# Norm steps spread between matmul groups in a diffusion backbone kernel

## The chip, the cores and the metric

One Trainium2 chip, all 8 cores, one program on each; core i works on batch i // 2 and one half of its sequence. The metric is device time in microseconds of the slowest core for one execution.

## The reference

Two layers of a backbone over latent tokens with a context prefix. Cut to what matters:

```python
for l in range(DEPTH):                       # DEPTH = 2
    h = h + 0.5 * mx[2] * swiglu(norm_modulate(h, norm_ffn1[l], mx[0], mx[1]), w_ffn1_in[l], w_ffn1_out[l])
    n = norm_modulate(h, norm_mix[l], mx[3], mx[4])
    h = h + mx[5] * mix_latent(n, kc, vc, ...)   # pooling mixer || windowed attention, then w_out
    h = h + 0.5 * mx[8] * swiglu(norm_modulate(h, norm_ffn2[l], mx[6], mx[7]), w_ffn2_in[l], w_ffn2_out[l])
return rmsnorm(h, norm_final)

def norm_modulate(x, g, shift, scale):       # x / sqrt(mean(x*x) + EPS) * g * (1 + scale) + shift
    return rmsnorm(x, g) * (1 + scale) + shift
```

The context tokens go through the same steps with their own modulation. D_MODEL is 1024, D_FF 2816, the sequence 4096, the context 256.

## The kernel before

The residual stream `hT` stays in SBUF in float32, 1024 features as 8 blocks of 128 partitions, by 2560 columns (tokens: latent, context, halo). Matmuls take bfloat16. A small scheduler (`Sched`) records operations in the order in which Python emits them; each engine runs its own operations strictly in that order, and the scheduler adds semaphore waits where an operation reads or writes a key that another wrote or read. So the order of emission is the order on each engine, and nothing reorders it later. All matmuls are recorded by `mm`: line 111 is the last one of a group, line 113 the others. All DMA starts are recorded by line 131.

A norm of a tile of n columns (`norm_mod`, which calls `rstd_of`) is: 8 squares on ScalarE (line 345), into a ring of 4 buffers; after each, one matmul with a matrix of ones on TensorE, which sums over the partitions into the PSUM tile `pss`; a square root on ScalarE (349) and a reciprocal on VectorE (351) into the one buffer `rstd`; then for each of the 8 blocks a multiply (365, VectorE, or GpSimd in the attention stage) into one of two `tmp` buffers and a scaled write on ScalarE (368) into the bfloat16 tile that the matmuls read. Where the tile crosses from latent to context columns, each block needs two or three of those multiply and write pairs (`colset_ranges`).

Four stages use it:

- FFN (`ffn`): columns in two segments of 1280, 1152 or 1024, each cut into subtiles of at most 512. For a segment: 22 blocks of the gate and up matmuls (411 to 417), then the out stage: for each of 8 output blocks d the weight load `wo` (POOL queue), and for each subtile 22 matmuls into one of two `py` tiles and the residual update `resid` on VectorE (378). After each d from 1 on, one whole norm of a subtile of the next segment is emitted (423 to 438).
- Pool part of `mix`: tiles of 512 columns, two buffers `nbuf`. The next tile's whole norm is emitted first, then this tile's up to 4 groups of 8 matmuls (487) into two `pa` tiles, evacuated by ScalarE (468) and VectorE (470) in turn.
- KV part: the next tile's whole norm first, then cos and sin loads (SP queue), two K groups of 16 matmuls each followed by three VectorE operations for the rotation (538, 540, 542), and up to 4 V groups of 8 matmuls of 128 columns, copied by ScalarE (550) out of two `py` tiles.
- Attention part: per tile the Q projection, the score and value blocks, then the next tile's norm with its multiplies on GpSimd, then `emit_wout`: 8 groups of 8 matmuls with `resid` on VectorE.

Of the kernel before, what the change touches and what calls it, by code (L numbers as in the profile page):

```python
# [11 lines left out]
D = 1024  # L12
# [166 lines left out]
def build(upto="final", dump=False):  # L179
# [3 lines left out]
    with es:  # L183
# [152 lines left out]
        def hkeys(k, c0, n):  # L336
            return [("h", k, b) for b in range(c0 // 128, (c0 + n + 127) // 128)]
# [3 lines left out]
        def rstd_of(c0, n):  # L341
            for k in range(8):
                si = cnt["sq"] % NSQ
                cnt["sq"] += 1
                S.op("act", lambda e, k=k, si=si: e.activation(sqr[si][:, 0:n], hT[:, k, c0:c0 + n], AF.Square),  # L345
                     reads=hkeys(k, c0, n), writes=[("sq", si)])
                S.mm(pss[:, 0:n], [(ones, sqr[si][:, 0:n])], reads=[("ones",), ("sq", si)],
                     writes=[("pss",)] if k in (0, 7) else [], start=(k == 0), stop=(k == 7))
            S.op("act", lambda e: e.activation(rstd[:, 0:n], pss[:, 0:n], AF.Sqrt, bias=epsb[:, 0:1], scale=1.0 / D),  # L349
                 reads=[("pss",), ("epsb",)], writes=[("rstd",)])  # L350
            S.op("dve", lambda e: e.reciprocal(rstd[:, 0:n], rstd[:, 0:n]),  # L351
                 reads=[("rstd",)], writes=[("rstd",)])

        def norm_mod(c0, n, i_norm, dst, dst_keys, eng="dve"):
            rstd_of(c0, n)
            shift_i = 3 * i_norm
            par = curp["par"]
            modraw, Amod = modraw_l[par], Amod_l[par]
            for k in range(8):
                for (a, m, t) in colset_ranges(c0, n):  # L360
                    off = a - c0
                    ti = cnt["tmp"] % 2
                    cnt["tmp"] += 1
                    tmp = tmp_s[ti]
                    S.op(eng, lambda e, k=k, a=a, m=m, off=off, tmp=tmp: e.tensor_tensor(  # L365
                        tmp[:, 0:m], hT[:, k, a:a + m], rstd[:, off:off + m], ALU.mult),
                        reads=hkeys(k, a, m) + [("rstd",)], writes=[("tmp", ti)])
                    S.op("act", lambda e, k=k, m=m, t=t, off=off, tmp=tmp: e.activation(  # L368
                        dst(k, off, m), tmp[:, 0:m], AF.Identity, bias=modraw[:, shift_i * 8 + k, t:t + 1],
                        scale=Amod[:, i_norm, k, t:t + 1]),  # L370
                        reads=[("tmp", ti), ("modraw", par, shift_i), ("Amod", par, i_norm)], writes=dst_keys(k))
# [11 lines left out]
        def ffn(l, f, i_norm, segs, extra=(), pre=()):  # L383
# [7 lines left out]
            def seg_norm(c0, sn):  # L391
                for sti, (off, n) in enumerate(subtiles(sn)):
                    yield lambda sti=sti, off=off, n=n: norm_mod(
                        c0 + off, n, i_norm,
                        lambda k, o2, m: nTb[:, k, off + o2: off + o2 + m],
                        lambda k: [("nT", k, sti)])
# [3 lines left out]
            for si, (c0, sn) in enumerate(segs):  # L400
# [22 lines left out]
                nxt = list(seg_norm(*segs[si + 1])) if si + 1 < len(segs) else []  # L423
                for d in range(8):
                    slot = cnt["o"] % 2
                    cnt["o"] += 1
                    S.dma("pool", None, wo_s[slot], wo[l, f, d].rearrange("p (j c) -> p j c", j=NJ),
                          writes=[("wo", slot)])
                    for sti, (off, n) in enumerate(sts):
                        pi = cnt["p"] % 2  # L430
                        cnt["p"] += 1
                        S.mm(py[pi][:, 0:n], [(wo_s[slot][:, j, :], gTb[:, j, off:off + n]) for j in range(NJ)],
                             reads=[("wo", slot)] + [("g", j, sti) for j in range(NJ)], writes=[("py", pi)])
                        resid((("py", pi), py[pi]), c0 + off, n, i_norm, d)
# [10 lines left out]
        def mix(l):  # L445
# [28 lines left out]
            def tile_norm(ti, c0, n):  # L474
                nb = nbuf[ti % 2]
                norm_mod(c0, n, 1, lambda k, o2, m: nb[:, k, o2:o2 + m], lambda k: [("nTt", ti % 2, k)], eng="dve")

            tile_norm(0, *pcols[0])
            for ti, (c0, n) in enumerate(pcols):
                if ti + 1 < len(pcols):  # L480
                    tile_norm(ti + 1, *pcols[ti + 1])
                nb = nbuf[ti % 2]
                for tb in range(n // 128):
                    blk = c0 // 128 + tb
                    pi = cnt["p"] % 2
                    cnt["p"] += 1
                    S.mm(pa[pi][:, :], [(nb[:, k, tb * 128:(tb + 1) * 128], wu[:, k, :]) for k in range(8)],
                         reads=[("wu",)] + [("nTt", ti % 2, k) for k in range(8)], writes=[("pa", pi)])
                    evac(utok[:, blk, :], pa[pi][:, :], [("pa", pi)], [("utok", blk)])
# [35 lines left out]
            tile_norm(0, *kvcols[0])  # L525
            for ti, (c0, n) in enumerate(kvcols):
                if ti + 1 < len(kvcols):
                    tile_norm(ti + 1, *kvcols[ti + 1])
                nb = nbuf[ti % 2]
                S.dma("sp", None, cst[:, 0, 0:n], cosT[:, c0:c0 + n], writes=[("cs", 0)])  # L530
                S.dma("sp", None, cst[:, 1, 0:n], sinT[:, c0:c0 + n], writes=[("cs", 1)])
                nk = [("nTt", ti % 2, k) for k in range(8)]
                for g in range(2):
# [4 lines left out]
                    S.op("dve", lambda e, g=g, n=n: e.tensor_tensor(rt[0][:, 0:n], pa[g][:, 0:n], cst[:, 0, 0:n], ALU.mult),  # L538
                         reads=[("pa", g), ("cs", 0)], writes=[("rt", 0)])
                    S.op("dve", lambda e, g=g, n=n: e.tensor_tensor(rt[1][:, 0:n], pb[g][:, 0:n], cst[:, 1, 0:n], ALU.mult),  # L540
                         reads=[("pb", g), ("cs", 1)], writes=[("rt", 1)])
                    S.op("dve", lambda e, g=g, n=n, c0=c0: e.tensor_tensor(kT[:, g, c0:c0 + n], rt[0][:, 0:n], rt[1][:, 0:n], ALU.add),
                         reads=[("rt", 0), ("rt", 1)], writes=[("kT", g, c0)])
                for tb in range(n // 128):
# [5 lines left out]
                    S.op("act", lambda e, pi=pi, blk=blk: e.copy(  # L550
                        Vaug[:, blk, :, 0:64], py[pi][:, 0:128].rearrange("p (g d) -> p g d", g=2)),
                        reads=[("py", pi)], writes=[("Vaug",)])
            S.barrier()
# [14 lines left out]
            def q_norm(c0, n):  # L568
                norm_mod(c0, n, 1, lambda k, o2, m: nTt[:, k, o2:o2 + m], lambda k: [("nTt", k)], eng="pool")
# [39 lines left out]
            def emit_wout(c0, n):  # L609
                for d in range(8):  # L610
                    pairs = [(wou[:, c, d * 128:(d + 1) * 128], poolout[:, c, c0:c0 + n]) for c in range(4)]
                    pairs += [(wou[:, 4 + c, d * 128:(d + 1) * 128], aot[:, c, 0:n]) for c in range(4)]
                    pi = d % 2
                    rd = [("wou",)] + [("aot", c) for c in range(4)]
                    S.mm(pa[pi][:, 0:n], pairs, reads=rd, writes=[("pa", pi)])
                    resid((("pa", pi), pa[pi]), c0, n, 1, d)

            q_norm(*qtiles[0])
            for ti, (c0, n) in enumerate(qtiles):
# [253 lines left out]
```

How the kernel before makes its waits and increments, by code:

```python
    def _waits(self, eng, d):  # L72
        seen = self.seen[eng]
        for s, v in d.items():
            if seen.get(s, 0) < v:
                seen[s] = v
                h = self.sems[s]
                self.ops[eng].append(lambda e, h=h, v=v: e.wait_ge(h, v))
# [10 lines left out]
    def op(self, eng, fn, reads=(), writes=()):  # L89
        self._waits(eng, self._deps(reads, writes))
        sname = "s_" + eng
        h = self.sem(sname)
        self.cnt[sname] += 1
        ev = (sname, self.cnt[sname])
        self.ops[eng].append(lambda e, fn=fn, h=h: fn(e).then_inc(h, 1))
        self.nins[eng] += 1
        self._commit(ev, reads, writes)
# [1 line left out]
    def mm(self, out, pairs, reads, writes, start=True, stop=True):  # L99
# [1 line left out]
        h = self.sem("s_pe")  # L101
        self.cnt["s_pe"] += 1
        ev = ("s_pe", self.cnt["s_pe"])
        n = len(pairs)
        for i, pr in enumerate(pairs):
            l, r = pr[0], pr[1]
            o_i = pr[2] if len(pr) > 2 else out
            st_i = pr[3] if len(pr) > 3 else (start and i == 0)
            sp_i = pr[4] if len(pr) > 4 else (stop and (i == n - 1))
            if i == n - 1:
                self.ops["pe"].append(lambda e, l=l, r=r, o_i=o_i, st_i=st_i, sp_i=sp_i: e.matmul(o_i, l, r, start=st_i, stop=sp_i).then_inc(h, 1))
            else:
                self.ops["pe"].append(lambda e, l=l, r=r, o_i=o_i, st_i=st_i, sp_i=sp_i: e.matmul(o_i, l, r, start=st_i, stop=sp_i))
        self.nins["pe"] += n
```

## Time and profile before

| what | value |
|---|---|
| median of 2 runs | 3877.12 us (3821.97 and 3932.27) |
| profiled execution, its own time | 3818.78 us |
| its span on the slowest core | 3817.2 us |
| spans of the 8 cores | 3804.2 to 3817.2 us |
| TensorE busy | 3105.3 us (81%), 17596 matmuls |
| VectorE busy | 1296.6 us (34%) |
| ScalarE busy | 1116.5 us (29%) |
| GpSimd busy | 392.6 us (10%) |
| mean granted TensorE clock | 0.912 on that core |

The shares are means over stages with different limits. Matmuls are pipelined, so a busy TensorE isn't one at its peak. The two runs lie 3% apart; the profiled execution is like the faster of them.

### The profile page before, as it was taken

The page shows a single profiled execution, that of the slowest core. Times are in us where ns is not written, and L with a number is a line of the kernel's source. Part 1 is how long each engine was busy: PE and PEld are TensorE (multiplying, and loading weights), DVE is VectorE, ACT ScalarE, POOL GpSimd, SP SyncE. Part 2 cuts the span into 40 slices and gives each one's busy share as a digit, 9 for nine tenths or more (in the row PEclk, how much of TensorE's full clock was granted, in tenths as well). Part 3 has the DMA queues.
Part 4 walks back from the last instruction along what each step waited for, and adds up shares of the span by engine and source line. Part 5 has one row for each costly group of instructions (what it writes and reads, how often), then busy time and mean ns, then how long its engine had stood idle before and what let it go on. Part 6 is the DMA issues. An engine that isn't in the chain of part 4 may idle for free.

```text
span 3817.2 us, 51112 instructions; the slowest of 8 cores (3804.2 to 3817.2 us)
## 1 busy us (share of the span) xinstructions
PE 3105.3 (81%) x17596; PEld 1555.3 (41%) x17596; DVE 1296.6 (34%) x1711; ACT 1116.5 (29%) x1956; POOL 392.6 (10%) x560
## 2 busy tenths in 40 slices
PE   1699899945668866998997998999466887799996
PEld 0355455413333333554553454555132333243442
DVE  0312322142655663223122223121425566313114
ACT  0312211054544434122111313110545354312112
POOL 1010000000033210110100000000001222000000
PEclk9899999976789988999998999999767999899998
DMA  8365343301120004643653241343112000243444
GB/s 184 66 106 86 59 77 56 57 16 20 29 49 12 5 1 73 106 86 59 114 92 55 48 73 32 67 73 60 27 20 57 20 12 1 45 82 66 71 72 119
DMA packets 75965, 224.21 MB, mean 59 GB/s; under 512 B 9156, under 2 KB 14532, under 8 KB 74184
## 3 DMA queue, kind: packets, MB, share of 16 engines
q0 software_dynamic: 63328, 192.24, 29.6%
q1 hardware_dynamic: 12392, 28.70, 2.4%
q8 instruction: 154, 2.52, 0.3%
q14 instruction: 91, 0.75, 0.1%
HBM read 404.74 MB, written 8.39 MB: 108 GB/s over the span
## 4 chain that ended last, share of the span: by engine, by line
PE 66%; DVE 16%; ACT 7%; issue 5%; DMA 3%; POOL 2%; DVEq 0%; ACTq 0%; SPq 0%; POOLq 0%
PE ps L113 56%; PE ps L111 10%; DVE arena L601 6%; ACT arena L368 4%; DVE arena L351 4%; DVE arena L365 3%; DVE arena L606 2%; POOL arena L634 1%; DMA arena<-wmod 1%; DMA arena<-cT 1%; ACT arena L345 1%; ACT arena L349 1%; DVE arena L669 0%; POOL arena L365 0%; DMA arena<-wo 0%
## 5 line engine op out<-in xcount | busy, mean ns | idle before, releaser
L113 PE MATMUL ps<-arena 128*128 128x512 bf16 (+3 forms) x15132 | 2816.9, 331 | 432.4 <-ACT arena L468 74.7
L113 PEld LDWEIGHTS ps<-arena 128*128 128x128 bf16 x15132 | 1353.4, 100 | 1677.8 <-issue 575.3
L111 PE MATMUL ps<-arena 128*128 128x512 bf16 (+5 forms) x2464 | 825.7, 346 | 262.7 <-ACT arena L345 205.4
L417 DVE TENSOR_TENSOR arena<-arena,ps 128x512 bf16<-128x512 f32 (+2 forms) x484 | 291.6, 603 | 1149.1 <-PE ps L111 1113.1
L415 ACT ACTIVATE arena<-ps 128x512 f32<-128x512 f32 (+2 forms) x484 | 256.2, 530 | 1167.4 <-PE ps L111 1158.0
L111 PEld LDWEIGHTS ps<-arena 128*128 128x128 bf16 (+1 forms) x2464 | 246.1, 100 | 566.9 <-issue 438.6
L368 ACT ACTIVATE arena<-arena 128x512 bf16<-128x512 f32 (+3 forms) x488 | 329.7, 709 | 280.6 <-DVE arena L365 192.1
L378 DVE SCALAR_TENSOR_TENSOR arena<-ps,arena 128x512 f32<-128x512 f32 (+3 forms) x288 | 173.9, 619 | 592.7 <-PE ps L111 592.7
L345 ACT ACTIVATE arena<-arena 128x512 bf16<-128x512 f32 (+3 forms) x440 | 220.6, 582 | 388.8 <-DVE arena L378 223.4
L601 DVE RECIPROCAL arena<-ps 64x512 f32<-64x512 f32 x70 | 235.2, 3360 | 64.9 <-PE ps L111 58.3
L351 DVE RECIPROCAL arena<-arena 128x512 f32<-128x512 f32 (+3 forms) x55 | 169.2, 3076 | 230.9 <-ACT arena L349 230.7
L365 DVE TENSOR_TENSOR arena<-arena 128x512 f32<-128x512 f32 (+3 forms) x408 | 220.2, 550 | 79.7 <-ACT arena L368 69.7
L588 ACT ACTIVATE arena<-ps 128x512 bf16<-128x512 f32 x334 | 173.3, 600 | 102.5 <-PE ps L111 102.4
L131 POOL DMA_DIRECT2D arena<-wab x176 | 93.9, 534 | 918.9 <-PE ps L111 781.1
L131 POOL DMA_DIRECT2D arena<-wmod x144 | 76.8, 534 | 681.6 <-PE ps L111 671.0
L365 POOL TENSOR_TENSOR arena<-arena 128x512 f32<-128x512 f32 (+1 forms) x80 | 88.0, 1131 | 321.6 <-DVE arena L351 317.9
L131 POOL DMA_DIRECT2D arena<-wo x64 | 33.9, 532 | 742.1 <-PE ps L111 742.1
L634 POOL TENSOR_TENSOR arena<-arena 64x512 bf16<-64x512 f32 (+1 forms) x72 | 88.5, 1230 | 105.3 <-DVE arena L630 102.6
L470 DVE CAST arena<-ps 128x512 bf16<-128x512 f32 (+1 forms) x36 | 24.6, 683 | 141.4 <-PE ps L111 141.4
L606 DVE TENSOR_TENSOR arena<-ps,arena 64x256 bf16<-64x256 f32 x140 | 58.4, 417 | 15.0 <-DVE arena L601 0.5
L628 DVE TENSOR_TENSOR arena<-ps,arena 128x512 f32<-128x512 f32 (+1 forms) x36 | 24.4, 677 | 114.4 <-POOL arena L634 76.0
L131 POOL DMA_DIRECT2D arena<-win x6 | 5.3, 891 | 539.5 <-ACT arena L345 324.5
(32 smaller groups left out, 258.7 us busy)
## 6 DMA issues: line engine op xcount, KB each, us to landing
arena<-wab POOLq DMA_DIRECT2D x176, 512.0 KB, 6.2
arena<-wo POOLq DMA_DIRECT2D x64, 704.0 KB, 6.5
arena<-wmod POOLq DMA_DIRECT2D x144, 256.0 KB, 5.6
arena<-xT SPq DMA_DIRECT2D x8, 1280.0 KB, 25.9
outT<-arena SPq DMA_DIRECT2D x32, 256.0 KB, 2.2
arena<-cosT SPq DMA_DIRECT2D x17, 256.0 KB, 2.8
arena<-sinT SPq DMA_DIRECT2D x17, 256.0 KB, 2.8
arena<-win POOLq DMA_DIRECT2D x2, 2048.0 KB, 18.1
```

The costliest lines, as they stand in the source:

```text
L111: self.ops["pe"].append(lambda e, l=l, r=r, o_i=o_i, st_i=st_i, sp_i=sp_i: e.matmul(o_i, l, r, start=st_i, stop=sp_i).then_inc(h, 1))
L113: self.ops["pe"].append(lambda e, l=l, r=r, o_i=o_i, st_i=st_i, sp_i=sp_i: e.matmul(o_i, l, r, start=st_i, stop=sp_i))
L131: self.ops[eng].append(lambda e: e.dma_start(out=out, in_=in_).then_inc(h, 16))
L345: S.op("act", lambda e, k=k, si=si: e.activation(sqr[si][:, 0:n], hT[:, k, c0:c0 + n], AF.Square), reads=hkeys(k, c0, n), writes=[("sq", si)])
L351: S.op("dve", lambda e: e.reciprocal(rstd[:, 0:n], rstd[:, 0:n]), reads=[("rstd",)], writes=[("rstd",)])
L365: S.op(eng, lambda e, k=k, a=a, m=m, off=off, tmp=tmp: e.tensor_tensor(tmp[:, 0:m], hT[:, k, a:a + m], rstd[:, off:off + m], ALU.mult), re ...
L368: S.op("act", lambda e, k=k, m=m, t=t, off=off, tmp=tmp: e.activation(dst(k, off, m), tmp[:, 0:m], AF.Identity, bias=modraw[:, shift_i * 8 ...
L378: S.op("dve", lambda e, a=a, m=m, t=t, o2=o2: e.scalar_tensor_tensor(hT[:, d, a:a + m], pst[1][:, o2:o2 + m], gate[:, i_norm, d, t:t + 1], ...
L415: S.op("act", lambda e, pi=pi, n=n: e.activation(sa_s[pi][:, 0:n], pa[pi][:, 0:n], AF.Silu), reads=[("pa", pi)], writes=[("sa", pi)])
L417: S.op("dve", lambda e, pi=pi, n=n, j=j, off=off: e.tensor_tensor(gTb[:, j, off:off + n], sa_s[pi][:, 0:n], pb[pi][:, 0:n], ALU.mult), rea ...
L588: S.op("act", lambda e, stp=stp, pti=pti: e.activation(PT[pti], stp[:, :], AF.Exp, scale=0.125), reads=[stkey], writes=[("PT", pti)])
L601: S.op("dve", lambda e: e.reciprocal(rcp[64:128, :], pvp[64:128, :]), reads=[pvkey], writes=[("rt", 0)])
```

## The change

The norm is cut into a list of steps, each a closure: 8 steps of a square with its ones-matmul, one step `fin` with square root and reciprocal, and one step for each multiply and write. `interleave(main, side)` emits one main step and then `per` side steps, with `per` the number of side steps over that of main steps, rounded up; what is left of the side steps comes at the end. In the FFN's out stage the main steps are the 24 (or 16) groups of 22 matmuls with their `resid`, and the side steps are those of all subtiles of the next segment. In the pool part the main steps are the utok groups with their evacuation, in the KV part the two K groups with their rotation and the V groups with their copies; the side steps are those of the next tile. In the attention part the first nine steps come before wout as one block and the other steps between its 8 groups. The norm ahead of a stage's first tile stays as it was.

```diff
-        def norm_mod(c0, n, i_norm, dst, dst_keys, eng="dve"):
-            rstd_of(c0, n)
+        def norm_steps(c0, n, i_norm, dst, dst_keys, eng="dve"):
+            steps = rstd_steps(c0, n)
...
             for k in range(8):
                 for (a, m, t) in colset_ranges(c0, n):
+                    steps.append(lambda k=k, a=a, m=m, t=t: mod_step(k, a, m, t))
+            return steps
+
+        def interleave(main, side):
+            side = list(side)
+            nm = max(len(main), 1)
+            per = (len(side) + nm - 1) // nm
+            for st in main:
+                st()
+                for _ in range(per):
+                    if side:
+                        side.pop(0)()
+            while side:
+                side.pop(0)()
...
-                    if d >= 1 and nxt:
-                        nxt.pop(0)()
-                for t in nxt:
-                    t()
+                interleave(main, nxt)
...
             for ti, (c0, n) in enumerate(pcols):
-                if ti + 1 < len(pcols):
-                    tile_norm(ti + 1, *pcols[ti + 1])
...
+                side = tile_norm(ti + 1, *pcols[ti + 1]) if ti + 1 < len(pcols) else []
+                interleave([lambda tb=tb: utok_step(ti, tb, c0) for tb in range(n // 128)], side)
...
             for ti, (c0, n) in enumerate(kvcols):
-                if ti + 1 < len(kvcols):
-                    tile_norm(ti + 1, *kvcols[ti + 1])
+                side = tile_norm(ti + 1, *kvcols[ti + 1]) if ti + 1 < len(kvcols) else []
...
+                cs_load()
+                main = [lambda g=g: k_step(g) for g in range(2)] + [lambda tb=tb: v_step(tb) for tb in range(n // 128)]
+                interleave(main, side)
...
-                if ti + 1 < len(qtiles):
-                    q_norm(*qtiles[ti + 1])
-                emit_wout(c0, n)
+                side = q_norm(*qtiles[ti + 1]) if ti + 1 < len(qtiles) else []
+                for st in side[:9]:
+                    st()
+                interleave([lambda d=d: wout_step(c0, n, d) for d in range(8)], side[9:])
```

## Rows read from the trace of the kernel before

**Rows 1.** The chain that ended last: its share of the span by engine.
```profile
PE 66%; DVE 16%; ACT 7%; issue 5%; DMA 3%; POOL 2%; DVEq 0%; ACTq 0%; SPq 0%; POOLq 0%
```

**Rows 2.** Windows, residual updates of one out stage: from:to, length, busy (count), clock, DMA.
```profile
345.76:461.09 115.33, 15.58 (x24) 0.96 0.35 59
659.70:750.74 91.04, 17.89 (x40) 1.00 0.27 48
1685.22:1798.64 113.42, 15.68 (x24) 0.95 0.35 60
2308.55:2423.09 114.54, 15.68 (x24) 0.94 0.29 52
3454.04:3540.52 86.48, 11.81 (x16) 0.98 0.38 69
```

**Rows 3.** Timeline, first FFN's out stage: start, us, engine, line, operation, idle before.
```profile
345.48 4.70 PE L113 MATMUL ps<-arena 128*128 128x512 bf16 x21
362.12 2.46 PE L113 MATMUL ps<-arena 128*128 128x256 bf16 x21
369.99 3.35 DVE L351 RECIPROCAL arena<-arena 128x512 f32<-128x512 f32 x1 [4.71 <-ACT arena L349]
374.23 1.52 ACT L368 ACTIVATE arena<-arena 128x512 bf16<-128x512 f32 x2 [4.34 <-DVE arena L365]
379.88 1.40 DVE L378 SCALAR_TENSOR_TENSOR arena<-ps,arena 128x512 f32<-128x512 f32 x2
380.88 3.72 PE L113 MATMUL ps<-arena 128*128 128x256 bf16 x21 [3.55 <-DVE arena L378]
```

**Rows 4.** Timeline, the same stage: matmuls after a longer and after a shorter wait.
```profile
404.34 3.94 PE L113 MATMUL ps<-arena 128*128 128x256 bf16 x21 [6.97 <-DVE arena L378]
422.24 2.45 PE L113 MATMUL ps<-arena 128*128 128x256 bf16 x21 [2.18 <-DVE arena L378]
```

**Rows 5.** Windows, pool stage, ScalarE writes: three tiles of layer 0, four of layer 1.
```profile
774.80:791.47 16.67, 6.11 (x9) 0.70 0.00 1
791.47:813.02 21.55, 6.10 (x8) 0.74 0.00 0
...
834.48:864.34 29.86, 12.05 (x24) 0.67 0.00 1
2706.30:2781.20 74.90, 21.95 (x32) 0.76 0.00 0
```

**Rows 6.** Timeline, pool stage of layer 0, one tile from its start on.
```profile
791.37 0.57 ACT L468 CAST arena<-ps 128x512 bf16<-128x512 f32 x1
792.20 3.15 PE L113 MATMUL ps<-arena 128*128 128x512 bf16 x7 [9.05 <-ACT arena L468]
796.34 4.27 ACT L345 ACTIVATE arena<-arena 128x512 bf16<-128x512 f32 x8
801.34 0.69 ACT L349 ACTIVATE arena<-ps,arena 128x512 f32<-128x512 f32 x1 [0.72 <-PE ps L111]
805.58 1.29 DVE L365 TENSOR_TENSOR arena<-arena 128x512 f32<-128x512 f32 x2
```

**Rows 7.** Windows, KV stage, ScalarE writes: three tiles of layer 0, four of layer 1.
```profile
948.62:965.39 16.77, 6.10 (x8) 0.81 0.00 0
965.39:985.21 19.82, 6.21 (x9) 0.76 0.10 28
...
1004.66:1031.75 27.09, 12.06 (x25) 0.75 0.07 21
2851.38:2927.17 75.79, 26.32 (x40) 0.79 0.07 22
```

**Rows 8.** Timeline, KV stage of layer 0, one tile from its start on.
```profile
965.30 0.60 ACT L550 CAST arena<-ps 128x128 bf16<-128x128 f32 x2
967.97 4.27 ACT L345 ACTIVATE arena<-arena 128x512 bf16<-128x512 f32 x8
977.42 1.29 DVE L365 TENSOR_TENSOR arena<-arena 128x512 f32<-128x512 f32 x2
```

More of the change, by code:

```diff
@@ L339, in build, with rstd_steps, sq_step @@
         cnt = {"tmp": 0, "sq": 0, "ab": 0, "o": 0, "p": 0, "pt": 0, "pv": 0, "st": 0}
-        def rstd_of(c0, n):
-            for k in range(8):
+        def rstd_steps(c0, n):
+            steps = []
+            def sq_step(k):
                 si = cnt["sq"] % NSQ
                 cnt["sq"] += 1
-                S.op("act", lambda e, k=k, si=si: e.activation(sqr[si][:, 0:n], hT[:, k, c0:c0 + n], AF.Square),
+                S.op("act", lambda e: e.activation(sqr[si][:, 0:n], hT[:, k, c0:c0 + n], AF.Square),
                      reads=hkeys(k, c0, n), writes=[("sq", si)])
@@ L348, in rstd_of, with fin @@
                      writes=[("pss",)] if k in (0, 7) else [], start=(k == 0), stop=(k == 7))
[L349 to L352, printed above, removed]
-        def norm_mod(c0, n, i_norm, dst, dst_keys, eng="dve"):
-            rstd_of(c0, n)
+            def fin():
+                S.op("act", lambda e: e.activation(rstd[:, 0:n], pss[:, 0:n], AF.Sqrt, bias=epsb[:, 0:1], scale=1.0 / D),
+                     reads=[("pss",), ("epsb",)], writes=[("rstd",)])
+                S.op("dve", lambda e: e.reciprocal(rstd[:, 0:n], rstd[:, 0:n]),
+                     reads=[("rstd",)], writes=[("rstd",)])
+            for k in range(8):
+                steps.append(lambda k=k: sq_step(k))
+            steps.append(fin)
+            return steps
+        def rstd_of(c0, n):
+            for st in rstd_steps(c0, n):
+                st()
+        def norm_steps(c0, n, i_norm, dst, dst_keys, eng="dve"):
+            steps = rstd_steps(c0, n)
             shift_i = 3 * i_norm
@@ L358, in norm_mod, with mod_step @@
             modraw, Amod = modraw_l[par], Amod_l[par]
+            def mod_step(k, a, m, t):
+                off = a - c0
+                ti = cnt["tmp"] % 2
+                cnt["tmp"] += 1
+                tmp = tmp_s[ti]
+                S.op(eng, lambda e: e.tensor_tensor(tmp[:, 0:m], hT[:, k, a:a + m], rstd[:, off:off + m], ALU.mult),
+                     reads=hkeys(k, a, m) + [("rstd",)], writes=[("tmp", ti)])
+                S.op("act", lambda e: e.activation(
+                    dst(k, off, m), tmp[:, 0:m], AF.Identity, bias=modraw[:, shift_i * 8 + k, t:t + 1],
+                    scale=Amod[:, i_norm, k, t:t + 1]),
+                    reads=[("tmp", ti), ("modraw", par, shift_i), ("Amod", par, i_norm)], writes=dst_keys(k))
             for k in range(8):
                 for (a, m, t) in colset_ranges(c0, n):
[L361 to L371, printed above, removed]
+                    steps.append(lambda k=k, a=a, m=m, t=t: mod_step(k, a, m, t))
+            return steps
+        def norm_mod(c0, n, i_norm, dst, dst_keys, eng="dve"):
+            for st in norm_steps(c0, n, i_norm, dst, dst_keys, eng):
+                st()
[4 more added lines that the diff above has]
+            for st in main:
+                st()
+                for _ in range(per):
[3 more added lines that the diff above has]
+                side.pop(0)()
         def resid(pst, c0, n, i_norm, d):
@@ L422, in ffn, with out_step, wo_load @@
                             extra.pop(0)()
-                nxt = list(seg_norm(*segs[si + 1])) if si + 1 < len(segs) else []
+                nxt = seg_norm(*segs[si + 1]) if si + 1 < len(segs) else []
+                main = []
+                def out_step(d, sti, off, n, slot):
+                    pi = cnt["p"] % 2
+                    cnt["p"] += 1
+                    S.mm(py[pi][:, 0:n], [(wo_s[slot][:, j, :], gTb[:, j, off:off + n]) for j in range(NJ)],
+                         reads=[("wo", slot)] + [("g", j, sti) for j in range(NJ)], writes=[("py", pi)])
+                    resid((("py", pi), py[pi]), c0 + off, n, i_norm, d)
+                def wo_load(d, slot):
+                    S.dma("pool", None, wo_s[slot], wo[l, f, d].rearrange("p (j c) -> p j c", j=NJ),
+                          writes=[("wo", slot)])
                 for d in range(8):
@@ L426, in ffn @@
                     cnt["o"] += 1
-                    S.dma("pool", None, wo_s[slot], wo[l, f, d].rearrange("p (j c) -> p j c", j=NJ),
-                          writes=[("wo", slot)])
                     for sti, (off, n) in enumerate(sts):
[L430 to L434, printed above, removed]
-                    if d >= 1 and nxt:
-                        nxt.pop(0)()
-                for t in nxt:
-                    t()
+                        if sti == 0:
+                            main.append(lambda d=d, sti=sti, off=off, n=n, slot=slot: (wo_load(d, slot), out_step(d, sti, off, n, slot)))
+                        else:
+                            main.append(lambda d=d, sti=sti, off=off, n=n, slot=slot: out_step(d, sti, off, n, slot))
+                interleave(main, nxt)
             while extra:
@@ L475, in tile_norm, with utok_step @@
                 nb = nbuf[ti % 2]
-                norm_mod(c0, n, 1, lambda k, o2, m: nb[:, k, o2:o2 + m], lambda k: [("nTt", ti % 2, k)], eng="dve")
-            tile_norm(0, *pcols[0])
-            for ti, (c0, n) in enumerate(pcols):
-                if ti + 1 < len(pcols):
-                    tile_norm(ti + 1, *pcols[ti + 1])
[L482 to L489, printed above, removed]
+                return norm_steps(c0, n, 1, lambda k, o2, m: nb[:, k, o2:o2 + m], lambda k: [("nTt", ti % 2, k)], eng="dve")
+            def utok_step(ti, tb, c0):
+                nb = nbuf[ti % 2]
+                blk = c0 // 128 + tb
+                pi = cnt["p"] % 2
+                cnt["p"] += 1
+                S.mm(pa[pi][:, :], [(nb[:, k, tb * 128:(tb + 1) * 128], wu[:, k, :]) for k in range(8)],
+                     reads=[("wu",)] + [("nTt", ti % 2, k) for k in range(8)], writes=[("pa", pi)])
+                evac(utok[:, blk, :], pa[pi][:, :], [("pa", pi)], [("utok", blk)])
+            for st in tile_norm(0, *pcols[0]):
+                st()
+            for ti, (c0, n) in enumerate(pcols):
+                side = tile_norm(ti + 1, *pcols[ti + 1]) if ti + 1 < len(pcols) else []
+                interleave([lambda tb=tb: utok_step(ti, tb, c0) for tb in range(n // 128)], side)
             oblocks = list(range(16)) if last else list(range(19))
@@ L568, in q_norm @@
             def q_norm(c0, n):
-                norm_mod(c0, n, 1, lambda k, o2, m: nTt[:, k, o2:o2 + m], lambda k: [("nTt", k)], eng="pool")
+                return norm_steps(c0, n, 1, lambda k, o2, m: nTt[:, k, o2:o2 + m], lambda k: [("nTt", k)], eng="pool")
             def emit_scores(item, sel):
@@ L607, in emit_pv, with wout_step @@
                          reads=[pvkey, ("rt", 0)], writes=[("aot", 2 * g), ("aot", 2 * g + 1)])
[L609 to L618, printed above, removed]
+            def wout_step(c0, n, d):
+                pairs = [(wou[:, c, d * 128:(d + 1) * 128], poolout[:, c, c0:c0 + n]) for c in range(4)]
+                pairs += [(wou[:, 4 + c, d * 128:(d + 1) * 128], aot[:, c, 0:n]) for c in range(4)]
+                pi = d % 2
+                rd = [("wou",)] + [("aot", c) for c in range(4)]
+                S.mm(pa[pi][:, 0:n], pairs, reads=rd, writes=[("pa", pi)])
+                resid((("pa", pi), pa[pi]), c0, n, 1, d)
+            for st in q_norm(*qtiles[0]):
+                st()
             for ti, (c0, n) in enumerate(qtiles):
```

29 lines of the change are left out of this document (17 added, 12 removed).

## The prediction

> **What bounds the kernel now.** I read the chain of work that ended last first: two thirds of it is TensorE, the rest mostly VectorE and ScalarE [rows 1]. So filling TensorE's holes is worth something, but only where a hole is really on the path. Then I looked at each place where a norm runs.
>
> In the FFN's out stage TensorE does 22 matmuls per output tile, 4.70 us for 21 of them with the last one's drain of 0.38, so 0.216 us each and 4.75 per group of 512 columns [rows 3]. The same 24 groups take 91.04 us where no norm is in the way (second segment of the first FFN), and 115.33, 113.42 and 114.54 us where three norms are emitted between them; the 16 groups of the last FFN take 86.48 [rows 2]. The reason stands in the timeline: the residual update of the first group after a norm starts only after that norm's reciprocal and eight multiplies on VectorE, PSUM has two `py` tiles, so TensorE sits idle 3.55 us behind it, and then runs 21 matmuls of 256 columns in 3.72 us instead of 2.46 [rows 3]. That slowness is the clock: after waits of 3.55 and 6.97 us the same 21 took 3.72 and 3.94, after a wait of 2.18 us it took 2.45 [rows 3, 4].
>
> In the pool and KV stages the norm itself is the path. I measure a tile from the end of one norm's last ScalarE step (call it T0; the tile is then ready for its matmuls) to the same moment of the next: 16.67 and 16.77 us where the next norm's squares follow at once, 21.55 and 19.82 where the old tile's evacuations come between, 29.86 and 27.09 for the last tile, whose columns fall into three ranges and need 24 multiplies [rows 5, 7]. TensorE's granted clock is 0.67 to 0.81 on the mean of such a tile, so it is at times at 1.2 GHz, the lower of its two levels [rows 5, 7].
>
> **The change, part by part.** Nothing is added or removed: the same squares, ones-matmuls, reciprocals, multiplies and ScalarE writes, in another place in each engine's fixed order. A norm issues no DMA; the weight and table loads keep their order on the POOL and SP queues, so nothing moves past another there.
>
> *The wout stage: nothing.* There the first nine steps still come before, and the eight multiplies run on GpSimd and their writes on ScalarE, while wout uses only TensorE and VectorE. So no engine's own order differs, and no key is shared. 0 us.
>
> *FFN: gain.* Three steps now follow each group (59 to 67 steps over 24 groups, 34 over 16). Norms cost 115.33 - 90.91 (91.04 less 0.13 for its split last update) = 24.4, 22.5 and 23.6 us, and 86.48 - (15 x 4.75 + 0.75) = 14.5, together 85.0 [rows 2]. The ones-matmuls' own time stays: 8 x 0.216 per 512 columns, less for the short tiles, 15.6 in all. So at most 69.4 can come back. A group of 4.75 us covers its three steps: even sqrt (0.69, with a table load before the first) and reciprocal (3.35) end before the `py` tile is wanted again, a whole group later [rows 3, 6]. But one hole opens: 17 steps are five threes and two, so the sixth group is followed by multiply 6, multiply 7 and the next norm's first square. TensorE's ones-matmul is queued right there, its square is queued on ScalarE behind the last write, and that behind multiplies behind the residual update. From the end of the preceding group of 512: update 0.75, three multiplies paced by two `tmp` tiles and ScalarE's 0.77 per write, the short group's update, two more multiplies and writes, square and its start: about 4.3 us idle (4.1 in the last FFN), then some 1.8 us at the lower clock (1.3 and 1.5 measured, up to 2.2 if all 21 run at half speed; I take the middle) [rows 3, 4]. The next boundary falls at the beginning of a triple and costs some 1.6 us, too short for the clock. So 7.7 us in three FFNs and 5.9 in the last: 29.0. Gain 69.4 - 29.0 = 40.4. Bounds: 69 without new holes; 25 if each first hole costs 6.97 us and 2.2 of clock (4 x 9.2 and the 3 x 1.6 of the second boundaries, from 69.4, with 3 for more).
>
> *KV: loss.* Before, the next norm's squares start 2.6 us after T0 and its first multiply at T0 + 12.0 [rows 8]; K0 follows the ones-matmuls at once and runs under the reciprocal. Now the order on TensorE is K0, three ones, K1, three ones, V0, two ones. K0's 16 matmuls start at T0 + 0.3 after about 10 us of idleness, so at the lower clock: there 7 with their drain took 3.15 us after a wait of 9.05, 0.43 each [rows 6]. I let that level last 4.2 us (an estimate: more than the 3.4 of 8 matmuls, less than the whole tile, whose mean clock is 0.76 to 0.81 [rows 7]), which gives 16 x 0.216 + 2.1 = 5.6. Then three ones 0.65, K1 3.46, 0.65, V0 some 0.5: T0 + 11.1. ScalarE must copy V0 before square 6, since the copy stands ahead of it: squares end at 12.7, the last ones-matmul at 13.3, sqrt 14.1, reciprocal 17.5, first multiply 17.6 instead of 12.0. From there 7.4 us as before (805.58 to 813.02) [rows 5, 6] plus two V copies of 0.27 to 0.30: 25.6 per tile. Layer 0: +8.8 on the first tile (16.77 before), +5.8 on each of two, and on the last (six steps a group; K1's rotation stands before the reciprocal) 33.4 against 27.09, +6.3. At the end the tail is 0.5 shorter: +26.2. Layer 1: 3 x 25.6 + 27.3 for its shorter last tile against 75.79, less 0.5: +27.8 [rows 7]. Sum +54.0.
>
> Bounds: a tile can't be under the 16.8 us of a bare norm, which would be a gain of some 9 us a layer; with K0, K1 and V0 wholly at the lower clock each tile takes 5.1 more, +41 in all.
>
> *Pool: small loss.* Five steps follow each utok group. Main 0 comes before the squares now, and ScalarE evacuates it before square 0: the squares start 4.14 us after such a group at the lower clock [rows 6], at T0 + 4.4; before, they started 4.87 after T0 (796.34 and 791.47). Main 1 stands between ones-matmul 4 and 5, so sqrt (0.69) starts at 10.2 and the reciprocal ends at 14.4, and evacuations 2 and 3 stand among the writes (+1.0): 22.9 against 21.55. The first tile pays 6.2 (16.67 before), two pay 1.35, the last 0.5; but at the end only tile 4's groups are left, 3.9 us less: +5.5. Layer 1 in the same way: 84.0 against 74.90, less 3.9: +5.2. Sum +10.7 [rows 5, 6]. Bounds: 16.7 a tile, a gain of some 10 a layer net; main 1 at the lower clock too, +14 in all.
>
> *Sum.* -40.4 + 54.0 + 10.7 = +24.3. The profiled execution took 3818.78 us (span 3817.2); that gives 3843. The two runs shown are 3821.97 and 3932.27 with a median of 3877.12; the profiled one agrees with the lower within 0.1%, so the forecast is for an execution of that kind.
>
> **Rivals.**
> - *Pool and KV come out even* (0.2): K0 and main 0 wake the clock sooner and the squares run far enough ahead on ScalarE that the serial chain per tile stays at about 20 us. For it: ScalarE may be four squares ahead. Against: squares 6 and 7 and the sqrt are behind the V0 copy by program order. Then only the FFN gain remains: 3818.8 - 40.4 = 3778.
> - *Interleaving hides everything* (0.1): no holes in the FFN (-69), tiles at a bare norm's 16.7 us in pool and KV (about -38): 3750 with the FFN part alone, 3711 with both. Against: a norm's steps are a chain and each one put between matmuls can only start later. Beside this stands the Trainium skill, Perfetto Trace Analysis, Optimization Strategy: regimes with different contended engines may gain from being interleaved. By that rule the sum would be about -107 instead of +24; the rows speak for it in the FFN, where TensorE is the contended engine, and against it in KV, where a tile's 19.82 us are a chain over three engines [rows 7, 8].
> - *The clock stays low, slower than before* (0.1): TensorE idles some 10 us in each pool and KV tile, and the bare matmuls no longer follow a run of ones-matmuls that had raised the clock. If K0, K1 and main 1 all run at the lower level, +41 and +14 are added: 3898. It passes 2% from 3895, so it needs all of it. For it: clock 0.67 in one pool tile [rows 5]; against: the other tiles' means of 0.70 to 0.81 lie well above the 0.5 of the lower level.
> - The forecast (0.6), its own range 3815 to 3875.
>
> **Numbers.** 3843 for the likeliest. The range 3775 to 3880 takes in the forecast with a little above its own range and the first rival (3778), and leaves out the second and the third, 0.2. About 2% (76 us) is what a measurement of this kernel can tell: faster by that needs nearly all of the second rival, 0.03; slower needs the third whole, 0.05; within 0.92.
>
> **What would show it.** In the FFN: the 24 groups at about 102 us, with one TensorE wait of about 4 us released by a square, two steps before the end of the first norm. In KV: 25 to 26 us a tile, first multiply near T0 + 17.6. In pool: 23 a tile. In the attention stage: no change. Wrong it would be if a KV tile stayed at 20 us, or if the FFN stage fell to 95.

## The result, and the profile after

The changed kernel takes 3847.60 us (median of 11 runs, the lowest 3845.03). The kernel before takes 3824.45 us (median of 10). The ratio is 1.0058, with an interval of 1.0046 to 1.0070: slower by 22 us, small but well outside the interval. Seven of these ten lie between 3821.97 and 3829.53; the higher of the two runs that stood ahead of the prediction (3932.27) is one of three slower executions, and it pulled the median of those two up to 3877. The profiled execution of the changed kernel took 3844.07 us, its span is 3842.5 us against 3817.2 before, so +25.3.

TensorE is now a larger part of the chain of work that ended last (69%; 66% in [rows 1]). The first line below is that chain by engine. The other two are the group of all matmuls but the last of each group, before and after: busy time, mean ns of one, then the idle time before them and what ended most of it.

```profile
PE 69%; DVE 14%; ACT 6%; issue 5%; DMA 2%; POOL 2%; DVEq 0%; another core or an unknown queue 0%; ACTq 0%; SPq 0%; POOLq 0%
L113 PE MATMUL ps<-arena 128*128 128x512 bf16 (+3 forms) x15132 | 2816.9, 331 | 432.4 <-ACT arena L468 74.7
L113 PE MATMUL ps<-arena 128*128 128x512 bf16 (+3 forms) x14855 | 2792.2, 331 | 554.1 <-ACT arena L380 200.9
```

TensorE waits 554 us in front of these matmuls; before it was 432, with 75 of them put down to an evacuation. Now 201 are put down to line 380, ScalarE's write of the normed tile, the last link of a norm. In front of line 111, which has the ones-matmuls and the last matmul of each group, the idle time fell from 262.7 to 210.1 us, so all in all TensorE's waiting grew by 69 us. (Lines after the change: square 347, square root 353, reciprocal 355, multiply 378, write 380, residual update 411, utok evacuation 510 and 512, rotation of K 585 to 589, copy of V 598.)

**FFN: faster.** Windows over the residual updates of the four out stages, after (columns as in [rows 2]):

```profile
347.00:450.90 103.90, 15.76 (x24) 0.97 0.38 65
...
1707.17:1809.65 102.48, 15.76 (x24) 0.98 0.38 66
2320.63:2423.59 102.96, 15.77 (x24) 0.97 0.32 58
3485.08:3566.03 80.95, 11.91 (x16) 0.98 0.41 73
```

Against [rows 2] they are shorter by 11.43, 10.94, 11.58 and 5.53, together 39.5 us. One long hole is left in each. Timeline of the first out stage around it (start, duration, engine, line, operation, count, idle before and what ended it):

```profile
368.33 0.48 DVE L411 SCALAR_TENSOR_TENSOR arena<-ps,arena 128x256 f32<-128x256 f32 x1
...
368.73 1.39 DVE L378 TENSOR_TENSOR arena<-arena 128x512 f32<-128x512 f32 x2
369.50 1.52 ACT L380 ACTIVATE arena<-arena 128x512 bf16<-128x512 f32 x2 [0.18 <-DVE arena L378]
370.94 2.69 ACT L347 ACTIVATE arena<-arena 128x512 bf16<-128x512 f32 x5
372.07 7.25 PE L113 MATMUL ps<-arena 128*128 128x512 bf16 x21 [4.42 <-ACT arena L347]
```

The sixth group's update, two multiplies, two writes, and then the next norm's first square: its ones-matmul stands ahead of the seventh group on TensorE, which waits 4.42 us (the record of that ones-matmul is missing here; its weight load stands at 371.66, so some 0.4 us of the 4.42 is the matmul itself). The 21 matmuls after it take 7.25 us where 21 such took 4.70 [rows 3].

**Pool: slower.** Windows over ScalarE's writes, from the end of one norm to the end of the next, layer 0 (answering [rows 5]), and below them the timeline of the first of these tiles (answering [rows 6]):

```profile
766.08:790.06 23.98, 6.18 (x8) 0.71 0.00 0
...
837.95:867.53 29.58, 12.12 (x24) 0.73 0.00 1
```

```profile
766.22 3.15 PE L113 MATMUL ps<-arena 128*128 128x512 bf16 x7 [13.26 <-ACT arena L380]
...
770.37 4.26 ACT L347 ACTIVATE arena<-arena 128x512 bf16<-128x512 f32 x8
771.25 2.55 PE L111 MATMUL ps<-arena 128*128 128x512 bf16 x5 [1.46 <-ACT arena L347]
773.60 3.16 PE L113 MATMUL ps<-arena 128*128 128x512 bf16 x7
...
777.46 1.67 PE L113 MATMUL ps<-arena 128*128 128x512 bf16 x7
777.72 0.69 ACT L353 ACTIVATE arena<-ps,arena 128x512 f32<-128x512 f32 x1 [3.09 <-PE ps L111]
```

The first three tiles take 24.0, 24.0 and 23.9 us where they took 16.67, 21.55 and 21.46 before. In the tile shown the first and the second utok group both run at the lower clock level (3.15 and 3.16 us for 7 matmuls; the third takes 1.67), and both stand in front of the square root.

**KV: slower still.** The same two views of the KV stage, layer 0 (answering [rows 7] and [rows 8]):

```profile
948.13:974.10 25.97, 6.40 (x8) 0.76 0.07 21
974.10:999.24 25.14, 6.39 (x8) 0.77 0.08 22
999.24:1025.10 25.86, 6.40 (x8) 0.76 0.07 21
1025.10:1056.44 31.34, 12.39 (x24) 0.72 0.06 18
```

```profile
948.03 2.17 ACT L347 ACTIVATE arena<-arena 128x512 bf16<-128x512 f32 x4
948.27 3.15 PE L113 MATMUL ps<-arena 128*128 128x512 bf16 x7 [11.91 <-ACT arena L380]
...
951.64 2.89 PE L113 MATMUL ps<-arena 128*128 128x512 bf16 x7
...
955.06 1.15 ACT L347 ACTIVATE arena<-arena 128x512 bf16<-128x512 f32 x2 [4.85 <-PE ps L111]
...
960.03 0.27 ACT L598 CAST arena<-ps 128x128 bf16<-128x128 f32 x1 [3.83 <-PE ps L111]
960.40 1.15 ACT L347 ACTIVATE arena<-arena 128x512 bf16<-128x512 f32 x2
...
962.27 0.69 ACT L353 ACTIVATE arena<-ps,arena 128x512 f32<-128x512 f32 x1 [0.73 <-PE ps L111]
...
966.52 1.29 DVE L378 TENSOR_TENSOR arena<-arena 128x512 f32<-128x512 f32 x2
```

ScalarE does four squares, waits 4.85 us until K0's matmuls let the ones-matmuls through and a square buffer comes free, does two more, waits 3.83 us until the first V group can be copied, and does the last two. The first multiply starts at T0 + 18.4 (966.52 less 948.13), where it was T0 + 12.0.

Two clearings on VectorE mark the stage's start (lines 523 before, 567 after) and, for all that it computes, its end (562, 614). Their groups name the start in layer 0 and in layer 1. Of before, then of after:

```profile
L523 DVE MEMSET arena<- x2: 2192/2192/2192, 932.6 to 2835.3; 128x2560 bf16 x2
L562 DVE MEMSET arena<- x2: 3472/3472/3472, 1045.4 to 2939.8; 128x4096 bf16 x2
```

```profile
L567 DVE MEMSET arena<- x2: 2192/2192/2192, 932.1 to 2844.1; 128x2560 bf16 x2
L614 DVE MEMSET arena<- x2: 3472/3472/3472, 1069.0 to 2971.5; 128x4096 bf16 x2
```

KV took 112.8 and 104.5 us, it takes 136.9 and 127.4: +47.0. The pool stage, from its first T0 (774.80 before, 766.08 after) to the first clearing, went from 157.8 to 166.0, and in layer 1 from 129.0 to 137.4: +16.6. From the end of KV to the last residual update of wout it is 384.3 before and 385.0 after in layer 0, 323.9 and 323.2 in layer 1. So -39.5 + 16.6 + 47.0 = +24.1, against +25.3 by the spans.

### The profile page after: what moved, and what is told of

It reads as the page before. It is cut to its first block, busy times and chain, and to the rows that moved or that the text cites. A ratio compares the mean times of both kernels' runs of the same rounds, so it can differ in the third digit from the quotient of the medians.

```text
span 3842.5 us, 50807 instructions; the slowest of 8 cores (3830.3 to 3842.5 us)
## 1 busy us (share of the span) xinstructions
PE 3062.0 (80%) x17287; PEld 1555.3 (40%) x17596; DVE 1291.7 (34%) x1711; ACT 1114.7 (29%) x1956; POOL 392.6 (10%) x560
## 4 chain that ended last, share of the span: by engine, by line
PE 69%; DVE 14%; ACT 6%; issue 5%; DMA 2%; POOL 2%; DVEq 0%; another core or an unknown queue 0%; ACTq 0%; SPq 0%; POOLq 0%
PE ps L113 59%; PE ps L111 10%; DVE arena L653 6%; ACT arena L380 3%; DVE arena L355 3%; DVE arena L378 2%; DVE arena L658 1%; POOL arena L686 1%; DMA arena<-wmod 1%; DMA arena<-cT 1%; ACT arena L347 1%; ACT arena L353 1%; DVE arena L722 0%; ACT arena L640 0%; ACT arena L510 0%
## 5 line engine op out<-in xcount | busy, mean ns | idle before, releaser
L111 PE MATMUL ps<-arena 128*128 128x512 bf16 (+4 forms) x2432 | 792.8, 342 | 210.1 <-ACT arena L347 157.9
L353 ACT ACTIVATE arena<-ps,arena 128x512 f32<-128x512 f32 (+3 forms) x55 | 35.8, 650 | 98.4 <-PE ps L111 83.4
## 6 DMA issues: line engine op xcount, KB each, us to landing
arena<-xT SPq DMA_DIRECT2D x8, 1280.0 KB, 25.6
```

The lines of the kernel that those rows point to most:

```text
L111: self.ops["pe"].append(lambda e, l=l, r=r, o_i=o_i, st_i=st_i, sp_i=sp_i: e.matmul(o_i, l, r, start=st_i, stop=sp_i).then_inc(h, 1))
```

## The experiments

Theory: the FFN gains because there the norm's steps lie under long groups of matmuls. Pool and KV lose because there the norm's own chain sets the time, and matmuls and evacuations now stand in front of its links. Rivals: the loss is the clock (TensorE's groups run at 1.2 GHz, the lower level), or the two halves of the change disturb each other. Each kernel below is the changed one with the edit shown; "ratio" is its time over that of the kernel before.

### The FFN part alone

```diff
-                interleave([lambda tb=tb: utok_step(ti, tb, c0) for tb in range(n // 128)], side)
+                for st in side:
+                    st()
+                for tb in range(n // 128):
+                    utok_step(ti, tb, c0)
...
+                for st in side:
+                    st()
                 cs_load()
...
-                interleave(main, side)
+                for st in main:
+                    st()
```

> The FFN's interleaving alone; pool and KV emit a tile's whole norm ahead of its matmuls, as before. Order theory (each step runs where it stands in its engine's queue): the four out stages take 103.9, 102.5, 103.0 and 81.0 us as in the changed kernel, 39.5 less than before in sum, and pool and KV are as before: ratio to the kernel before 0.990, about 3785 us. Rival that the norms in pool and KV cost nothing and the FFN's gain is lost elsewhere (lower clock in the filled stages): ratio 1.000 or above.

Measured: ratio 0.9924, interval 0.9890 to 0.9957. The out stages took 103.1, 102.0, 103.4 and 81.0 us, as in the changed kernel, and KV was back at 114.2 and 104.9 us (between the starts of the clearings). The gain is there, 29 us by the ratio with some 13 either way; the 39.5 of the windows lie inside. The interval is wide because of two of the six runs that the ratio rests on, 3817.96 and 3802.27 us; the other four took 3779.2 to 3785.1. The trace is that of the run of 3817.96: its slowest core reached the first out stage 36 us late (382.97 against 347.00), in code that all these kernels share.

### Pool, KV and wout alone

```diff
-                interleave(main, nxt)
+                for i, st in enumerate(main):
+                    st()
+                    if (i + 1) % len(sts) == 0 and i >= len(sts) and nxt:
+                        for t in nxt.pop(0):
+                            t()
+                for norm in nxt:
+                    for t in norm:
+                        t()
...
```

(Each norm's steps are a list of their own here, so that a whole norm can be emitted at once.)

> The other half: FFN as before, pool, KV and wout as in the changed kernel. Order theory: pool +16.6 and KV +46.9 us, wout 0, so ratio 1.0165, about 3887 us, and together with the FFN's half the two differences add up to that of the whole change (+23). Rival that the parts work on each other (clock or transfers carried from one stage to the next): the sum misses by more than 10 us.

Measured: ratio 1.0167, interval 1.0147 to 1.0187, median 3884.98 us. That is 64 us of loss; the windows gave 16.6 + 47.0 = 63.6. By the ratios the two halves add up to +35 us (64 less 29) where the whole change measured +22. That misses by 13 us, more than the 10 that the rival was given, but no more than the uncertainty of the FFN's ratio, so the ratios alone don't settle it. The stages do: with the FFN as before, the four out stages take 429.5 us (429.8 before), and KV takes 135.2 and 127.3 us (136.9 and 127.4 in the changed kernel). So neither half disturbs the other's stages by more than 2 us.

### FFN part alone, each ones-matmul one group later

Only the place of the ones-matmul is changed: it is kept in a list, which `flush` emits after the next group (or ahead of the square root, for the last ones), so that a late square holds up nothing. Pool and KV are as before the change.

```diff
-                S.mm(pss[:, 0:n], [(ones, sqr[si][:, 0:n])], reads=[("ones",), ("sq", si)],
-                     writes=[("pss",)] if k in (0, 7) else [], start=(k == 0), stop=(k == 7))
+                ones_mm = lambda: S.mm(pss[:, 0:n], [(ones, sqr[si][:, 0:n])], reads=[("ones",), ("sq", si)],
+                                       writes=[("pss",)] if k in (0, 7) else [], start=(k == 0), stop=(k == 7))
+                if late["on"]:
+                    late["mm"].append(ones_mm)
+                else:
+                    ones_mm()
...
             def fin():
+                flush()
...
-                interleave(main, nxt)
+                late["on"] = True
+                per_s = (len(nxt) + len(main) - 1) // len(main)
+                for st in main:
+                    st()
+                    flush()
+                    for _ in range(per_s):
+                        if nxt:
+                            nxt.pop(0)()
...
```

> As the FFN alone, and each ones-matmul is emitted one group of matmuls later than its square, so that TensorE no longer stands at a square that ScalarE has queued behind the last writes of the norm before. Order theory: the hole of 4.4 us and the low clock after it go in all four out stages, which fall to the 91 us of a bare stage plus 4 for the ones-matmuls (95 and 76): 29 us less than the FFN alone, ratio 0.982, about 3756 us. Rival that the hole comes from the multiplies on VectorE holding back the residual update and so a py tile: the hole stays, ratio 0.990.

Measured: ratio 0.9827, interval 0.9808 to 0.9847, median 3756.93 us. First and last out stage as windows, and the timeline at the former hole (square 353, ones-matmul 111):

```profile
349.21:445.64 96.43, 15.77 (x24) 1.00 0.41 70
...
3404.24:3480.16 75.92, 11.91 (x16) 1.00 0.43 78
```

```profile
373.69 2.69 ACT L353 ACTIVATE arena<-arena 128x512 bf16<-128x512 f32 x5
374.78 0.59 PE L111 MATMUL ps<-arena 128*128 128x512 bf16 x2
375.21 4.70 PE L113 MATMUL ps<-arena 128*128 128x512 bf16 x21
```

The square is as late as in the changed kernel, but TensorE has another group to do in the meantime: the 21 matmuls take 4.70 us without a wait, the granted clock is 1.00 in the whole stage. All four stages together take 364.5 us against 390.3 of the changed kernel and 429.8 before [rows 2]. So the holes and the lower clock behind them cost 26 us of a possible 65 (29.0 of 69.4 in the prediction), which shows the prediction's account of the FFN to be right in both directions.

### KV with TensorE kept busy

Matmuls whose result nobody reads fill TensorE's idle time at the end of each KV tile, so that K0 should start at the higher level, in an unchanged order.

```diff
                 interleave(main, side)
+                if ti + 1 < len(kvcols):
+                    nd = 60 if ti == 3 else 44
+                    S.mm(pmisc[:, :], [(ones, wkv[:, 0, 0:512])] * nd, reads=[("ones",), ("wkv",)], writes=[("pmisc",)])
```

> The changed kernel with 44 (60 in the last) matmuls of 512 columns into an unused PSUM tile at the end of each KV tile's queue on TensorE, whose result nobody reads: they fill its idle 10 us, and K0 starts at the higher clock level. Order theory: K0 takes 3.5 us instead of 5.6, a KV tile 23.4 instead of 25.5, in sum 17 us less than the changed kernel, so ratio to the kernel before 1.0015, about 3830 us; most of the loss stays. Rival that the low clock is the loss: a KV tile falls back to about 20 us, 43 less, ratio 0.995.

Measured: ratio 1.0069, interval 1.0044 to 1.0093, a miss. Windows from T0 to T0 of layer 0 for the three tiles that follow extra matmuls and carry a next norm, and the timeline on TensorE at the last tile:

```profile
969.85:993.22 23.37, 6.42 (x8) 1.00 0.08 23
993.22:1016.26 23.04, 6.42 (x8) 1.00 0.08 24
1016.26:1045.83 29.57, 12.45 (x24) 0.83 0.07 19
```

```profile
1037.68 14.98 PE L113 MATMUL ps<-arena 128*128 128x512 bf16 x59
...
1052.71 1.67 PE L113 MATMUL ps<-arena 128*128 128x512 bf16 x7
```

The tiles did as expected: granted clock 1.00, 23.4 and 23.0 us instead of 25.1 and 25.9. But the 60 extra matmuls began late, ran past the end of the norm (1045.83) and held up the last tile's K0 by 6.9 us (1052.71). That ate the gain: KV took 135.6 and 129.6 us, against 136.9 and 127.4 in the changed kernel.

### The same without the extra matmuls ahead of the last tile

```diff
-                if ti + 1 < len(kvcols):
-                    nd = 60 if ti == 3 else 44
+                if ti < 3:
+                    nd = 44
```

> As e4, but without the filling matmuls in the tile before the last, where they ran too late and held up the last tile's K0. Order theory: three tiles a layer start with K0 at the higher level and take 23.2 us as in e4's trace instead of 25.1 to 25.9, the tail is as in the changed kernel: about 13 us less than it, ratio to the kernel before 1.0025, about 3834 us. Most of the KV loss of 47 us stays. Rival that the low clock makes the loss: back to about 20 us a tile, ratio 0.995.

Measured: profiled execution 3831.48 us, as expected; the ratio, 1.0072 with an interval of 1.0021 to 1.0124, is too wide to tell anything. By the clearings KV took 130.3 and 122.7 us, 11.3 less than in the changed kernel. Of the 47 us 36 stay, with the extra matmuls ahead of three of the four tiles that carry a next norm. The clock is the smaller part of the loss.

### KV with the norm's first nine steps ahead

Squares, ones-matmuls, square root and reciprocal come before the first K group again; the multiplies and writes stay spread.

```diff
-                interleave(main, side)
+                for st in side[:9]:
+                    st()
+                interleave(main, side[9:])
```

What was expected of it, first for its profile:

> The changed kernel, but in the KV part the nine steps of squares, square root and reciprocal come as one block ahead of K0, and only the multiplies and writes stand between the groups. Order theory: squares start at T0, the first multiply stands at about T0 + 11 to 12 (K0's rotation is still ahead of it) instead of 18, a tile takes about 21 us, and of the KV loss of 47 us about 10 stay: ratio 0.996, about 3811 us. Rival that any step between the groups costs as much: no change, ratio 1.006.

The profiled execution took 3805.81 us; KV was 119.1 and 110.1 us. Then for its ratio:

> The kernel after with one edit, timed for a ratio: in the KV part the nine steps that lead to rstd come before the first K group as a block, the rest of the norm stays spread. Theory (the serial chain, delayed by K0, K1 and V0 in front of its links, makes the KV loss; in the profiled look with this edit the KV stage was 35 us under that of after): about 35 us less than after, 3812 us, ratio to before 0.997. Rival (the loss is the clock, and the order only moves idle time about): 3835 or more, 1.003 or above.

Measured: ratio 0.9959, interval 0.9944 to 0.9974, 3806.79 us; by the ratios that is 38 us under the changed kernel (1.0058). The clearings, one tile as a window, and its timeline from T0 = 968.45 (lines as in the changed kernel):

```profile
L567 DVE MEMSET arena<- x2: 2192/2192/2192, 932.4 to 2824.4; 128x2560 bf16 x2
L616 DVE MEMSET arena<- x2: 3472/3472/3472, 1051.5 to 2934.2; 128x4096 bf16 x2
```

```profile
968.45:989.29 20.84, 6.08 (x9) 0.75 0.08 26
```

```profile
974.04 0.69 ACT L353 ACTIVATE arena<-ps,arena 128x512 f32<-128x512 f32 x1 [0.93 <-PE ps L111]
...
980.04 1.28 DVE L378 TENSOR_TENSOR arena<-arena 128x512 f32<-128x512 f32 x2
980.82 1.52 ACT L380 ACTIVATE arena<-arena 128x512 bf16<-128x512 f32 x2 [6.09 <-DVE arena L378]
...
984.01 1.52 ACT L380 ACTIVATE arena<-arena 128x512 bf16<-128x512 f32 x2 [1.68 <-DVE arena L378]
```

KV is at 119.1 and 109.8: of the 47 us of loss 11.6 are left. The square root starts at T0 + 5.6 instead of T0 + 14.1. Part of what is left shows in the last two lines: between the second and the third write ScalarE waits 1.68 us for a multiply, because the second K group's rotation stands ahead of it on VectorE. TensorE's granted clock in this tile is 0.75, no higher than the 0.76 to 0.77 of the changed kernel's tiles, and still the 35 us came back. So most of the KV loss is the order.

### All three remedies

The FFN with the later ones-matmuls (the edit shown above; the diff here has pool and KV alone). In pool: nine steps, three utok groups, multiplies and writes, the last group. In KV: nine steps, the V groups, multiplies and writes, then the two K groups; so evacuations lie under the reciprocal or behind the writes.

```diff
-                interleave([lambda tb=tb: utok_step(ti, tb, c0) for tb in range(n // 128)], side)
+                main = [lambda tb=tb: utok_step(ti, tb, c0) for tb in range(n // 128)]
+                for st in side[:9] + main[:3] + side[9:] + main[3:]:
+                    st()
...
-                interleave(main, side)
+                for st in side[:9] + main[2:] + side[9:] + main[:2]:
+                    st()
```

> FFN as in e3 (ones-matmuls one group later). In pool and KV the nine steps come first, then the groups that ScalarE evacuates (three utok groups, the V groups), which run under the reciprocal, then the multiplies and writes, then the last utok group and the K groups. Order theory: FFN -65 us as in e3; a pool tile takes 17.4 us instead of 21.5 before, a KV tile 16.8 instead of 19.6, together about 44 less: ratio 0.970, about 3709 us. Rival that pool and KV cannot be under the tile times of the kernel before (evacuations are the bound): ratio 0.983 as e3.

Measured: ratio 0.9716, interval 0.9702 to 0.9729, median 3712.64 us. Windows of a pool tile and two KV tiles, and the timeline of the last of these, T0 = 933.58 (here square root 364, reciprocal 366, multiply 389, V copy 621):

```profile
774.67:791.85 17.18, 6.09 (x9) 0.80 0.00 0
916.82:933.58 16.76, 6.08 (x8) 0.84 0.01 1
933.58:950.69 17.11, 6.19 (x8) 0.90 0.10 32
```

```profile
938.67 0.69 ACT L364 ACTIVATE arena<-ps,arena 128x512 f32<-128x512 f32 x1 [0.94 <-PE ps L111]
...
939.46 3.35 DVE L366 RECIPROCAL arena<-arena 128x512 f32<-128x512 f32 x1 [2.61 <-ACT arena L364]
939.52 0.27 ACT L621 CAST arena<-ps 128x128 bf16<-128x128 f32 x1 [0.16 <-PE ps L111]
...
942.92 1.29 DVE L389 TENSOR_TENSOR arena<-arena 128x512 f32<-128x512 f32 x2
```

Each tile shown is now about as long as a bare norm (16.67 and 16.77 in [rows 5, 7]), 16.8 to 17.2 us where the kernel before had 19.5 to 21.6 for the tiles in the middle of a stage. The first multiply starts at T0 + 9.3. By the clearings KV takes 105.5 and 96.1 us (112.8 and 104.5 before), and pool in layer 0 takes 143.3 (157.8 before). The step from 0.9827 to 0.9716, 42 us, is pool and KV. This version beats both kernels, the one before by 109 us. No kernel changes the pool stage alone: that its loss comes from the groups in front of its square root rests on its trace and on this kernel, not on an experiment of its own.

## Why the prediction was right, and where it was wrong

**The time was right, the sign against the base was not.** The forecast of 3843 is within 0.1% of what was measured. But against the median that was shown, 3877.12, it reads as 0.9% faster, and the kernel is 0.58% slower. The step that failed is the choice of the base, in the paragraph *Sum*: the prediction saw that the profiled execution (3818.78) agrees with the lower of the two runs, added its +24.3 to that one, and left 3877.12 standing as the time before. The runs showed what belongs in its place: 3824.45, with seven of ten between 3821.97 and 3829.53. Taken from there the same sum says "slower by 24". The prediction held the number for it, 3821.97, and never stated that sign. The 2% that it called the limit of a measurement was too coarse as well: here +0.58% is told from nothing with an interval of 0.12% either way.

**That the sum came out is in part luck.** It says +24.3, the stages say +24.1. But KV came out 7.0 us below its term, pool 5.9 and the FFN 0.9 above theirs, and these errors cancel.

**FFN, -40.4 forecast, -39.5 measured.** The place and the releaser were right. The hole is 4.42, 4.41 and 4.41 us (4.3 forecast) and 3.73 in the last FFN (4.1), where the ones-matmul has its record and isn't in the number. In the first FFN the lower clock behind the hole costs 2.55 (7.25 less 4.70; 1.8 forecast), and the second boundary waits 0.96 and 0.29 us (1.6).

**KV, +54.0 forecast, +47.0 measured.** The mechanism was right, the tile too: 26.0, 25.1 and 25.9 against 25.6. K0 took some 6.3 us (948.27 to 954.6), not 5.6, so the first multiply was at T0 + 18.4 instead of 17.6; the rest of the tile took 0.4 less. Mis-sized were the last tile of layer 0 (31.3 instead of 33.4), the tiles of layer 1, whose four took 100.8 us together instead of 104.1, and the tail, 1.1 and 2.1 us shorter where 0.5 was put down for each layer. (The third tile of layer 0 was set against 19.82 us and had taken 19.45 before, 0.4 the other way.)

**Pool, +10.7 forecast, +16.6 measured.** Two terms failed. The tile was put at 22.9 and takes 24.0 in layer 0, 23.1 to 23.5 in layer 1: the prediction let the second utok group run at the higher level. In the tile shown it ran at the lower one, 1.49 us longer, and the square root started at T0 + 11.6 instead of 10.2; in the first three tiles of layer 1 the 7 matmuls took 2.23, 2.60 and 2.94 us, in part at the lower level. That is the pool half of the rival "The clock stays low", which the prediction had priced at +14. It makes about half of the miss, 2.9 of 5.9 us with the last tiles counted. The other half is the tail: what lies between the last norm's end and the first clearing was to be 3.9 us shorter in each layer. It is 3.7 shorter in layer 0 and only 1.1 in layer 1. There the clock is low too: behind the last norm of layer 1 (2791.14) TensorE's granted clock is 0.50, the lower level, all the way, where before (from 2781.20 on) it was 0.83 and then 0.79 over the first 19.5 us, with more utok groups still to run.

**Wout, 0.** With all that lies around it 0.7 us longer in layer 0 and 0.7 shorter in layer 1. Right.

**The rivals.** "Pool and KV come out even" fell: no KV tile is near 20 us. "Interleaving hides everything" fell for this order, yet its 3711 for the whole is what the last experiment reached with another one (3713). The Trainium skill, Perfetto Trace Analysis, Optimization Strategy, says that regimes with different contended engines may gain when interleaved: the FFN agrees (-39.5, and -65.3 with the later ones-matmuls), KV and pool do not (+47.0 and +16.6). The same section asks how dependencies can be made to start sooner; the experiment with the nine steps ahead agrees with that (-35 us in KV).

## What to carry to other kernels

Where a serial chain over several engines sets a stage's time, keep its links first in every engine's order and put other work only where the chain is on another engine anyway, here under the reciprocal and behind the last writes. Where TensorE is the bound, spread the chain between its groups, and emit a matmul that consumes another engine's result one group later than its producer. And read a forecast's sign against the same execution as its sum.

## What was not expected of the hardware

In the pool tile, 7 matmuls at the lower level (3.15 us), a pause of 1.46 us and then 5 ones-matmuls in 2.55 us did not bring the higher level back: the next 7 took 3.16 us, and only those after the following ones-matmuls took 1.67. In the KV tile, after 3.15 us for 7, the next 7 still took 2.89 without a longer wait between them. And a wait of 4.42 us in the FFN stage (the unrecorded ones-matmul in it) cost 2.55 us on the 21 matmuls of 512 columns behind it, where waits of 3.55 and 6.97 us had cost 1.3 and 1.5 on 21 of 256 columns [rows 3, 4].
